# A hybrid decoder layer on eight cores: recurrence over the prefix's first half first, own tokens loaded once and kept

## What was changed

Pass 0 takes the prefix's first part through all 8 channel blocks (steps 0 to 7), then the second part (8 to 15), then the own tokens (16 to 23). The second part starts with block 4, so that weights already in the ring are used again. The first part lies in `X` and the second one replaces it; the own tokens are loaded into `RG` once and stay. All eight gate projections move from the start into steps 3 to 7. The `kv` units move to steps 8 to 23, where before they lay in steps 3 to 20; the pooling units lie in steps 16 to 22. `w_a`, `w_x` and `w_pool` are laid out by the host as they lie on the chip.

```diff
@@ where, lru_name, FILL0, mixer_order
-    if g < 16:
-        return (g // 4) % 2, 4 * (g // 8) + g % 4
-    if g < 24:
-        return 2, (g - 12 if g < 20 else g - 20)
-    return 3, g - 24
+    return g // 8, ((g + 4) % 8 if g // 8 == 1 else g % 8)
...
-    return ("lru", 0 if g < 8 else 1 if g < 20 else 2 if g < 24 else 3, where(g)[1] // 2)
+    return ("lru", (g + 4) // 8, where(g)[1] // 2)
...
-FILL0[0] = [("gate", 6)]
-FILL0[1] = [("gate", 7)]
-for _s, _i in ((3, 0), (4, 1), (5, 2), (6, 3), (7, 5), (8, 6), (9, 8), (10, 9), (11, 11), (12, 12), (13, 14), (14, 15),
-               (15, 17)):
-    FILL0[_s] = kvs(_i, {6: 5, 8: 8, 10: 11, 12: 14, 14: 17}.get(_s, _i + 1))
-FILL0[16] = kvs(18, 20) + [("pool", 0), ("pool", 1)]
...
-FILL0[20] = kvs(29, 32) + [("map", 1), ("pool", 5)]
-FILL0[21] = [("pool", 6)]
-FILL0[22] = [("map", 2), ("pool", 7)]
-FILL0[23] = [("map", 3)]
+for _s in range(4):
+    FILL0[3 + _s] = [("gate", _s)]
+FILL0[7] = [("gate", _j) for _j in range(4, 8)]
+for _s, _lo, _hi in [(8 + _i, 2 * _i, 2 * _i + 2) for _i in range(8)] + [(16, 16, 18), (17, 18, 19), (18, 19, 21), (19, 21, 22),
+                     (20, 22, 24), (21, 24, 26), (22, 26, 29), (23, 29, 32)]:
+    FILL0[_s] = kvs(_lo, _hi)
+for _s, _c in ((16, 0), (17, 1), (17, 2), (18, 3), (19, 4), (19, 5), (20, 6), (21, 7)):
+    FILL0[_s].append(("pool", _c))
+for _s, _g in ((20, 0), (21, 1), (22, 2), (22, 3)):
+    FILL0[_s].append(("map", _g))
...
-    order = [("gate", j) for j in range(6)] + [("proj", 0)] if p == 0 else [("proj", 24), ("gate", 0), ("gate", 1)]
+    order = [("proj", 0)] if p == 0 else [("proj", 24), ("gate", 0), ("gate", 1)]
@@ the ring's use of H, and the buffer that a projection reads
-            s = min((s for s in _in if s < 8 or LAST[name] < H_LOW_ENDS), key=lambda s: (LAST.get(_in[s], 0), s))
+            s = min((s for s in _in if s < 8 or LAST[name] < H_ENDS[s]), key=lambda s: (LAST.get(_in[s], 0), s))
...
-            return (Dv, Xv, Dv, Xv)[where(g)[0]]
+            return (Xv, Xv, Dv, Xv)[where(g)[0]]
@@ tensor_program: four gate projections in quarters before, two projections of the recurrence now
-            def first_gates():
+            def first_projections():
+                w = slot(SLOT[lru_name(0)])
...
                 for q in range(4):
                     e.wait_ge(*d_first[q].at("w"))
-                    for j in range(4):
-                        ins = part(j, range(4 * q, 4 * q + 4))
+                    for g in range(2):
+                        for k in range(4 * q, 4 * q + 4):
+                            for tt in range(2):
+                                ins = e.matmul(bank(BANKS["lru", g] + tt),
...
@@ gpsimd_program: the queue of loads
             for q in range(4):
-                load(quarter(X, q), quarter(xk[0], q), d_first[q], "x")
-                for b in range(2):
-                    load(slot(SLOT["gate", 0, b])[:, q * 1024:(q + 1) * 1024],
+                load(quarter(X, q), quarter(xpk[0], q), d_first[q], "x")
+                load(slot(SLOT["lru", 0, 0])[:, q * 1024:(q + 1) * 1024],
...
-                if name == ("lru", 0, 0):
-                    load(RG[:, 16384:32768], xpk[0], d_x0, "x")
+                if name == ("lru", 1, 2):
+                    for q in range(4):
+                        load(quarter(RG[:, 16384:32768], q), quarter(xk[0], q), d_own[q], "x")
                 if name == ("kv", 0):
                     load(AB[:, 0:4096], memk, d_mem, "x")
-                    e.wait_ge(*m_gin.at(0, 7))
-                    load(X[:, :], xpk[1], d_x1, "x")
+                if name == ("kv", 1):
+                    e.wait_ge(*m_lru.at(7))
+                    for q in range(4):
+                        load(quarter(X, q), quarter(xpk[1], q), d_half[q], "x")
...
-                if name in (("kv", 14), ("kv", 15), ("kv", 16), ("kv", 17)):
-                    q = next(own)
-                    if q == 0:
-                        e.wait_ge(*m_lru.at(11))
-                    load(quarter(RG[:, 16384:32768], q), quarter(xk[0], q), d_own[q], "x")
```

More of the change, by code:

```diff
@@ L61 @@
 FILL0 = {s: [] for s in range(24)}
-FILL0[0] = [("gate", 6)]
-FILL0[1] = [("gate", 7)]
-for _s, _i in ((3, 0), (4, 1), (5, 2), (6, 3), (7, 5), (8, 6), (9, 8), (10, 9), (11, 11), (12, 12), (13, 14), (14, 15),
-               (15, 17)):
-    FILL0[_s] = kvs(_i, {6: 5, 8: 8, 10: 11, 12: 14, 14: 17}.get(_s, _i + 1))
-FILL0[16] = kvs(18, 20) + [("pool", 0), ("pool", 1)]
-FILL0[17] = kvs(20, 23) + [("pool", 2)]
-FILL0[18] = kvs(23, 26) + [("pool", 3)]
-FILL0[19] = kvs(26, 29) + [("pool", 4), ("map", 0)]
-FILL0[20] = kvs(29, 32) + [("map", 1), ("pool", 5)]
-FILL0[21] = [("pool", 6)]
-FILL0[22] = [("map", 2), ("pool", 7)]
-FILL0[23] = [("map", 3)]
+for _s in range(4):
[8 more added lines that the diff above has]
+    FILL0[_s].append(("map", _g))
 FILL1 = {0: [("gate", 2)], 1: [("gate", 3)], 2: [("gate", 4), ("gate", 5)], 3: [("gate", 6), ("gate", 7)],
@@ L80, in mixer_order @@
 def mixer_order(p):
-    order = [("gate", j) for j in range(6)] + [("proj", 0)] if p == 0 else [("proj", 24), ("gate", 0), ("gate", 1)]
+    order = [("proj", 0)] if p == 0 else [("proj", 24), ("gate", 0), ("gate", 1)]
     for s in range(NSTEP[p]):
-        if s + 1 < NSTEP[p]:
-            order.append(("proj", G0[p] + s + 1))
+        after = [("proj", G0[p] + s + 1)] if s + 1 < NSTEP[p] else []
+        if (p, s) != (0, 7):
+            order += after
         order += (FILL0, FILL1)[p][s]
         order.append(("gates", G0[p] + s))
+        if (p, s) == (0, 7):
+            order += after
     return order
@@ L177, in build_nc @@
     wall = dram("wall", [NWB, 128, 4096])
-    w_a = dram("w_a", [8, 128, 128])
-    w_x = dram("w_x", [8, 128, 128])
-    w_pool = dram("w_pool", [4, 256, 256])
+    w_a = dram("w_a", [128, 8 * 128])
+    w_x = dram("w_x", [128, 8 * 128])
+    w_pool = dram("w_pool", [128, 4 * 2 * 256])
     out_d = dram("out_tok", [TOK, D], kind="ExternalOutput")
@@ L244, in stage_at, with mix_at @@
             return AB[:, b:b + 1024]
-        def mix_at(p, mb):
-            b = 1024 * mb if p == 0 else 24576 + 1024 * mb
+        def mix_at(p, cc):
+            b = 1024 * (cc % 7) if p == 0 else 24576 + 1024 * (cc % 4)
             return (X if p == 0 else RG)[:, b:b + 1024]
@@ L283, in build_nc @@
         d_first = [sig(f"d_first{i}") for i in range(4)]
+        d_half = [sig(f"d_half{i}") for i in range(4)]
         d_own = [sig(f"d_own{i}") for i in range(4)]
-        d_x0, d_x1, d_xm, d_pp, d_wg, d_wp, d_mem, d_xh, d_gb = (
-            sig(n) for n in ("d_x0", "d_x1", "d_xm", "d_pp", "d_wg", "d_wp", "d_mem", "d_xh", "d_gb"))
+        d_xm, d_pp, d_wg, d_wp, d_mem, d_xh, d_gb = (
+            sig(n) for n in ("d_xm", "d_pp", "d_wg", "d_wp", "d_mem", "d_xh", "d_gb"))
         OU, OXC, OTI, OTA, OA = 5120, 7200, 10272, 12320, 14368
@@ L312, in build_nc @@
         ORDER = []
+        H_ENDS = {}
         for _p in range(NPASS):
@@ L317, in build_nc @@
                         else (u[0], _p, u[1] // 2) if u[0] in ("gate", "pool") else None)
-                if u == ("map", 0) and _p == 0:
-                    H_LOW_ENDS = _pos
-                if u == ("pool", 7) and _p == 0:
+                if u[0] == "map" and u[1] in (0, 2) and _p == 0:
+                    H_ENDS[8 + u[1] // 2] = _pos
+                if u == ("proj", 23):
                     D_ENDS = _pos
@@ L468, in proj_in @@
                 ring_wait(name)
[L469 to L475, removed]
                 if g == 24:
@@ L480, in proj_in, with half_wait @@
                 o = (where(g)[1] % 2) * 128
-                wide(b, lambda k: s[:, k * 256 + o:k * 256 + o + 128], lambda k: src[:, k, :], KC).then_inc(
-                    *m_lru.up(g))
+                def half_wait(k):
+                    if k % 4 == 0:
+                        e.wait_ge(*d_half[k // 4].at("x"))
+                wide(b, lambda k: s[:, k * 256 + o:k * 256 + o + 128], lambda k: src[:, k, :], KC,
+                     half_wait if g == 8 else None).then_inc(*m_lru.up(g))
             def gates(g):
@@ L525, in kv @@
                 m_kv.val["end", i] = m_kv.val[i, 1]
-            def first_gates():
-                pairs = [next_pair(a_gelu, 0, j) for j in range(4)]
-                w = [slot(SLOT["gate", 0, j // 2]) for j in range(4)]
-                for j in range(4):
[L532 to L540, removed]
+            def first_projections():
+                w = slot(SLOT[lru_name(0)])
+                for g in range(2):
+                    BANKS["lru", g] = next_pair(a_u, g)
                 for q in range(4):
                     e.wait_ge(*d_first[q].at("w"))
-                    for j in range(4):
-                        ins = part(j, range(4 * q, 4 * q + 4))
+                    for g in range(2):
+                        for k in range(4 * q, 4 * q + 4):
+                            for tt in range(2):
+                                ins = e.matmul(bank(BANKS["lru", g] + tt),
```

(71 more changed lines are left out.)

## The computation

```python
proj = x @ w_in                                   # [pool | lru | gate], 1024 columns each
y_pool = multiscale_pool(u_pool, ...)             # windows 2/4/8/16, then a 256x256 map per group
h = rg_lru(causal_depthwise_conv(u_lru, ...), ...)  # recurrence over all 4096 tokens
y = concatenate([y_pool, h * gelu(u_gate)]) @ w_out
x = layer_norm(ALPHA * x + y)
q = x @ w_q; k = mem @ w_k; v = mem @ w_v         # 4 heads, 256 memory tokens
x = layer_norm(ALPHA * x + softmax(q k / sqrt(512)) v @ w_o)
x = layer_norm(ALPHA * x + square(relu(x @ w_ff1)) @ w_ff2)
```

## The kernel as it stood

| what | value |
| --- | --- |
| time, median of 3 runs | 3010.67 us (3007.49 to 3011.56) |
| the profiled execution, own time | 3008.55 us |
| its span, slowest core | 3007.0 us (cores: 2986.4 to 3007.0) |
| TensorE busy over the span | 2841.2 us (94%) |
| VectorE / ScalarE busy | 1074.1 us (36%) / 791.4 us (26%) |
| start of the output projection of pass 0 (line 636) | 545.74 us |
| mean granted TensorE clock of the cores | 0.976 to 0.980 |

### One profiled run, no edit

How to read it: one execution, slowest core, us unless ns; L and a number is a source line. 1 busy time by engine, 2 the same in 40 slices (tenths; PEclk the granted TensorE clock), 3 DMA queues, 4 the chain that set the end, 5 groups by cost and what they waited for, 6 DMA issues and landing times.

```text
span 3007.0 us, 34025 instructions; the slowest of 8 cores (2986.4 to 3007.0 us)
## 1 busy us (share of the span) xinstructions
PE 2841.2 (94%) x13504; PEld 1317.3 (44%) x13504; DVE 1074.1 (36%) x1334; ACT 791.4 (26%) x987; POOL 174.1 (6%) x263
## 2 busy tenths in 40 slices
PE   6689898899999999999999997999999999999997
PEld 2256454344444444444444443443444444444443
DVE  0467566677601002002016767578211011011025
ACT  1458556123320120120220354031410210210203
POOL 1000000000000000000000000000000000000005
PEclk9789999899999999999999998999999999999998
DMA  9699997455663433434445734467643434434432
GB/s 156 98 166 173 174 176 149 144 153 138 119 121 60 95 71 73 82 70 84 77 92 140 167 60 117 141 151 140 124 84 69 85 71 83 76 66 86 83 57 112
DMA packets 133275, 329.50 MB, mean 110 GB/s; under 512 B 91520, under 2 KB 92800, under 8 KB 98944
## 3 DMA queue, kind: packets, MB, share of 16 engines
q0 software_dynamic: 37680, 251.74, 45.8%
q1 hardware_dynamic: 95440, 75.59, 8.8%
HBM read 516.11 MB, written 25.17 MB: 180 GB/s over the span
## 4 chain that ended last, share of the span: by engine, by line
PE 84%; DMA 6%; DVE 5%; issue 2%; another core or an unknown queue 1%; ACT 1%; POOL 0%; SPq 0%; POOLq 0%; DVEq 0%; ACTq 0%
PE pd L612 35%; PE pd L691 29%; PE pd L454 12%; DMA RG<-wall 4%; PE pd L668 3%; DVE A L944 2%; PE pd L636 2%; PE pd L503 2%; DMA X<-B 1%; DMA X<-xpk 1%; DVE A L947 1%; PE pd L516 1%; PE pd L521 1%; DVE X L947 0%
## 5 line engine op out<-in xcount | busy, mean ns | idle before, releaser
L612 PE MATMUL pd<-RG,H 128*128 128x512 bf16 x5376 | 1169.3, 380 | 11.8 <-DVE A L944 11.3
L691 PE MATMUL pd<-X,RG 128*128 128x512 bf16 x4096 | 885.5, 379 | 3.7 <-DMA X<-B 2.2
L612 PEld LDWEIGHTS pd<-RG,H 128*128 128x128 bf16 x5376 | 527.0, 98 | 652.1 <-issue 22.7
L691 PEld LDWEIGHTS pd<-X,RG 128*128 128x128 bf16 x4096 | 400.6, 98 | 487.5 <-issue 4.9
L947 DVE TENSOR_TENSOR A<-A,pd 128x512 f32<-128x512 f32 x192 | 131.8, 687 | 1093.9 <-PE pd L612 1093.9
L748 ACT ACTIVATE pd<-pd 128x1024 f32<-128x1024 f32 (+1 forms) x152 | 132.8, 874 | 1241.9 <-PE pd L691 1241.9
L944 DVE SCALAR_TENSOR_TENSOR A<-A,pd 128x512 f32<-128x512 f32 x192 | 130.5, 680 | 404.0 <-PE pd L612 367.7
L1174 POOL DMA_DIRECT2D RG<-wall x198 | 105.0, 534 | 2374.9 <-PE pd L612 1051.7
L454 PE MATMUL pd<-X,RG 128*128 128x512 bf16 x960 | 212.5, 382 | 21.8 <-DMA X<-xpk 21.5
L748 ACT ACTIVATE H<-pd 128x1024 bf16<-128x1024 f32 (+1 forms) x168 | 151.5, 902 | 52.6 <-PE pd L454 37.7
L454 PEld LDWEIGHTS pd<-X,RG 128*128 128x128 bf16 x960 | 94.4, 98 | 137.6 <-issue 26.2
(11 more groups left out here) (93 smaller groups left out, 1293.1 us busy)
## 6 DMA issues: line engine op xcount, KB each, us to landing
RG<-wall POOLq DMA_DIRECT2D x190, 1024.0 KB, 9.4
A<-xtok SPq DMA_DIRECT2D x16, 1024.0 KB, 8.9
RG<-lnp SPq DMA_DIRECT2D x12, 1024.0 KB, 8.9
H<-wall POOLq DMA_DIRECT2D x10, 1024.0 KB, 29.4
X<-xk POOLq DMA_DIRECT2D x8, 1024.0 KB, 18.2
RG<-m_s POOLq DMA_DIRECT2D x8, 1024.0 KB, 11.2
RG<-v_s POOLq DMA_DIRECT2D x8, 1024.0 KB, 7.2
out_tok<-A SPq DMA_DIRECT2D x8, 1024.0 KB, 4.1
```

Source lines behind the costliest of these rows:

```text
L612: ins = e.matmul(bank(b), lhsT=lhs(n), rhs=w[:, k * 512:(k + 1) * 512], start=(n == 0), stop=(n == nk_each * len(blocks) - 1))
L691: ins = e.matmul(bank(b), lhsT=s[:, k * 256 + o:k * 256 + o + 128], rhs=Xv[:, k, half * 512:(half + 1) * 512], start=(k == 0), stop=(k == ...
```

## On the chip

Change in run time: -0.64%.

The changed kernel takes 2989.62 and 2990.77 us, against 3010.67 us (median) before: a ratio of 0.9936, 95% interval 0.9916 to 0.9956.

A forecast was written before the change was run, and what follows sets the result against it. The prediction took TensorE to bound the kernel nearly everywhere. Its terms, -21 - 18 - 6 - 9 + 7 = -47 us, gave 2963 us, 8 in 10 between 2940 and 2990.

The forecast's parts named there:

- load of the second prefix part under the gate projections: Ahead of pass 0's output projection: the 4 MB load, idling TensorE 21.5 us, runs under gate projections 3 to 7: -21 us.
- the tail no longer paced by VectorE: End of the stage: pooling ends two steps earlier and six `kv` units fill TensorE's idle time: -18 us.
- waits for blocks in the middle (up to 480 us): Middle of the stage: the 11.1 us wait for a weight shrinks, as own tokens no longer cross the queue: -6 us.
- the start (all waits up to 93 us before, 82 us after): Projection 4 waits behind 11.5 MB, some 84 us instead of 93, and the quarters come faster: -9 us in all.
- the output projection's weights behind the fold units: Ahead of the output projection: its four blocks queue behind `kv` 28 and 29, with token loads beside them: +7 us.
- 6.8 us per MB: At the start: the rate at which projection 4 waits for the 11.5 MB ahead of it, some 84 us.
- stays almost full: The load queue moves about 2 MB less, of 70.3 MB at 85% of the engines' time, so slack is thin.
- 14 more units: Later steps of the stage: 14 more units share them, set against the shrinking 11.1 us wait; -6 us together.
- the 3.3 us ahead of the output projection: In the tail: TensorE idled 13.4 and 3.3 us where VectorE's pooling sums set the pace; part of -18 us.

## Review

### Why the prediction was right in its direction and wrong in its size

The forecast was 2963 us, a sum of -47; the kernel is 20 us faster. Its five terms, against the waits of the slowest core before and of the slowest after:

| term | forecast | in the traces |
| --- | --- | --- |
| load of the second prefix part under the gate projections | -21 | -21.5 |
| the tail no longer paced by VectorE | -18 | -20, and +6 for a new wait on ScalarE |
| waits for blocks in the middle (up to 480 us) | -6 | -4 (15.7 to 11.5) |
| the start (all waits up to 93 us before, 82 us after) | -9 | -6 (47.3 to 41.2) |
| the output projection's weights behind the fold units | +7 | +21 |

The last column sums to about -24; the output projection of pass 0 starts 25 us sooner on these two cores, 22 us in the mean of 8, and 2 us are lost again behind it.

**The main cause of the gain, right.** The gain of 20 us comes of covering one load. Before, TensorE idled 21.5 us for the 4 MB of the second prefix part. Now five gate projections lie between the moment its buffer comes free and its first use. With the first projection that reads it put ahead of four of them, and all else as changed, the kernel took 3012 us, as long as the kernel before. The new host layout of the small weights is worth 2 us at most: with the old one put back alone the kernel took 2991 to 2992 us.

**The step that failed.** The forecast said that the four blocks of the output projection would queue behind two fold units with token loads beside them, "+7". The wait is 21.0 us (19.1 to 23.2 over the cores). This one wait is the main cause of the shortfall: with it at 7 us the sum would have been 14 us lower. It is not a matter of two units but of the queue's length: three fold blocks and the four blocks go out within 19 us, after 40 us in which only two went out because no slot was free, and the last one takes 36.4 us to land. With three fold blocks all but left out of the queue, the wait fell from 20.9 to 5.5 us in the mean and the time to some 2971 us. Token loads held back moved the wait by less than 1 us in the mean. 7 us is what the forecast's own 6.8 us per MB gives for one block of 1 MB; seven were in the queue. It also said that the queue "stays almost full". Over 0 to 520 us it did (86.0% of the engines' time); from 400 to 460 us the engines were 60 to 70% busy, and this is the slack that was missed.

**The tail.** Its gain was counted rightly by itself, but the fill that brings it is what jams the weights. With the tail of before put back the kernel takes 2990.6 to 2996.2 us, about the same as with the new one: VectorE's 13.4 us wait and its neighbours trade places with the wait for weights. With the fold units brought forward so that one is left in the last step instead of three, and not a byte less, four of six runs took 2973 to 2975 us: 16 us of the missing 27.

**Sizes that don't come out.** For the start the forecast moved projection 4 from 93 to 84 us for 1 MB less ahead of it, but at its 6.8 us per MB that is 7 us, not 9. The projection started at 82.0 us, sooner than said, and the waits still shrank by 6 us only. Its "14 more units" in the later steps aren't in the order either: from step 8 on there are 32 fold units where there were 26, from step 16 on 16 where there were 14. Pooling ends one step earlier, not two. And the 3.3 us ahead of the output projection, which it gave to VectorE's pace, was ScalarE's in the trace.

**Not accounted for.** The forecast forgot ScalarE: its 6.1 us wait at the last folds, where its copies stand in order behind the decays of step 22, is new in the changed kernel, and some 8 us of ScalarE's stood ahead of the output projection when the fold units were moved. No run isolates it.

### What to carry to other kernels

Where work is moved as fill to the end of a stage, its own operands and those of the next stage share one queue and one ring: add up what is issued in the last steps in megabytes, not in units, and ask when the last slot comes free. The mean load of a queue hides this: 86% over the stage held 60 to 70% just ahead of the jam. Here the slack ahead of the wait for weights said that slots, not bytes, were short: moving the last users of slots a step or two earlier was worth 16 us of a 21 us wait, and another engine's wait took the rest. A single load that nothing covers can be nearly the whole gain of a large rearrangement; swapping two entries of the order shows it.

### What the runs showed of the hardware

In some runs one pair of cores (0 and 1, or 4 and 5) took 2987 to 3009 us while the other six stayed about as they were; it is seen in two of six runs with the fold units moved, in two of six with three blocks cut, and in two of nine with the token loads held back, and in none of the 14 runs of the kernel before that were taken beside them. The windows of core 0, with the fold units moved (columns: window, length, PE busy, granted clock, DMA share, GB/s):

```profile
330.00:350.00 20.00, 19.91 (x79) 0.84 0.97 151
350.00:370.00 20.00, 19.81 (x105) 0.81 1.03 193
...
450.00:470.00 20.00, 19.91 (x91) 0.81 0.59 110
470.00:490.00 20.00, 19.80 (x106) 0.81 0.55 101
```

TensorE was busy throughout these windows, so this isn't the fall from the higher level (2.4 GHz) to the lower (1.2 GHz) that follows on an idle stretch, as at 500 to 530 us of the changed kernel (0.66). Its matmuls of 512 columns average 436 ns in 400 to 450 us, against 379 on core 2. The output projection starts at 528 us on the pair and at 498 us on the six others, so the stretch costs 30 us; an estimate from the clock, 0.19 of the 160 us between 330 and 490 us, gives the same. It begins some 10 us after a wait for weights of 4.7 and 4.4 us on the two cores (until 323 and 324 us); core 2 has such a wait too, of 3.5 us, and is at 1.00 from 330 us on.

The Trainium skill, "TensorE: Matmul & The Clock Gate", section "Seeing it yourself", tells of a current limit at 13/16 of the clock that takes a whole die as soon as a third core on it starts dense matmuls, for as long as the load lasts. The 0.81 agrees. The rest doesn't: here only two of the die's four cores show it, for some 160 of 3,000 us, and in the profiled run of the changed kernel TensorE was busy for 2826 to 2842 of the first 2960 us on every core, at a mean granted clock of 0.978 to 0.981. What sets it off is open.
